# Eight of twelve modulation chunks multiplied and summed on VectorE, and the low-rank gates moved ahead of the second half of the queries

### What does this kernel compute?

```python
mod = jax.nn.silu(c) @ w_mod[i] + b_mod[i]          # (1, 1024) @ (1024, 6144)
sh1, sc1, g1, sh2, sc2, g2 = jnp.split(mod[:, None, :], 6, axis=-1)
h = _modulate(_rmsnorm(x, norm1_g[i]), sh1, sc1)
mod_c = jax.nn.silu(c_ctx) @ w_mod[i] + b_mod[i]    # of this only csh1, csc1 are used
csh1, csc1, cg1, csh2, csc2, cg2 = jnp.split(mod_c, 6, axis=-1)
hc = _modulate(_rmsnorm(ctx, norm1_g[i]), csh1, csc1)
# GLA: q, k, v, r = split(h @ w_in); low = h @ w_ga; z = low @ w_gb + b_g; decay = log_sigmoid(z) / 16
x = x + g1 * y                                      # y: the output of the GLA
h2 = _modulate(_rmsnorm(x, norm2_g[i]), sh2, sc2)   # into the experts
```

### What was edited?

Chunks 4 to 11 are no longer multiplied on TensorE. VectorE multiplies the eight 128 x 512 blocks of a chunk by silu(c), one scalar for each partition, and adds them up (`add_up`, eight passes, each waiting for the one before); the sums over the 128 partitions come from TensorE's four transposes and a reduction over 512 columns on VectorE (`summed_col`). ScalarE's copies of these chunks go. The product for c_ctx, which nothing reads in these chunks, goes as well. The loads of chunks 5 to 11 come in another order and into other slots. On TensorE the low-rank gates are computed after the keys, and their second product after the first half of the queries; all values follow the second half. VectorE interleaves its copies of the values with the scans, which it now runs for one direction as soon as its softplus is there.

```diff
-        FRONT_LOADS = [("k", 2), (4, 0), ("q", 1), (5, 0), ("v0", 2), (6, 0), ("v1", 1), (7, 0), (8, 0), (9, 0), ("r0", 2),
-                       (10, 0), ("r1", 1), (11, 0), (12, 2), (13, 0), (14, 2), (15, 1), ("o0", 0), ("o1", 2), (16, 1),
+        FRONT_LOADS = [("k", 2), (4, 0), ("q", 1), (5, 3), (6, 5), (7, 0), (8, 3), ("v0", 2), (9, 0), ("v1", 1), (10, 0),
+                       (11, 0), ("r0", 2), (12, 0), ("r1", 1), (13, 0), (14, 2), (15, 1), ("o0", 0), ("o1", 2), (16, 1),
                        (17, 4)]
+        SUMMED = range(4, 12)
...
-        SCAN_FILL = [[("v1", 0)], [("v1", 1), ("mod", 10)], [("state", 0)], [("r", 0)], [("r", 1), ("mod", 11)],
-                     [("r", 2), ("mod", 12)], [("r", 3), ("mod", 13)], [("mod", 14), ("mod", 15)]]
+        SCAN_FILL = [[("v1", 0)], [("v1", 1), ("col", 11)], [("state", 0), ("mod", 12)], [("r", 0)], [("r", 1)],
+                     [("r", 2), ("r", 3)], [("mod", 13)], [("mod", 14), ("mod", 15)]]
...
+        def sum_rows(m):
+            return (mod_rows[:, 0, :], mod_rows[:, 1, :], gate_rows[:, 0, 0:512], gate_rows[:, 0, 512:1024])[m % 4]
...
+            def summed_cols(m):
+                pe.wait_ge(mod_summed, m - SUMMED[0] + 1)
+                ps = banks.open(pe, f"col{m}", modcol_ready, m + 1)
+                rows = sum_rows(m)
+                for c in range(4):
+                    mm = pe.transpose(ps[:, c * P:(c + 1) * P], rows[:, c * P:(c + 1) * P], ident)
+                banks.filled(f"col{m}", mm)
...
                 project_T(f"k{h}", "k", [h], 512, hT, k_ready, h + 1, turned=0 if h == 0 else None)
-                if h == 1:
-                    mod(4)
-            mod(5)
-            for g in range(2):
-                project_T(f"q{g}", "q", [2 * g, 2 * g + 1], T, hT, q_ready, g + 1)
-            mod(6)
+                if h >= 2:
+                    summed_cols(h + 2)
...
             banks.filled("low", mm)
-            for t in range(2):
-                project(f"v0_{t}", "v0", 0, 512, t, hT, v_ready, t + 1)
+            summed_cols(6)
+            project_T("q0", "q", [0, 1], T, hT, q_ready, 1)
+            summed_cols(7)
...
                     banks.filled(f"z{h}{z}", mm)
-            for t in range(2, 4):
+            summed_cols(8)
+            project_T("q1", "q", [2, 3], T, hT, q_ready, 2)
+            for t in range(4):
                 project(f"v0_{t}", "v0", 0, 512, t, hT, v_ready, t + 1)
+                if t == 0:
+                    summed_cols(9)
             for t in (2, 3):
-                mod(5 + t)
                 project(f"v1_{t}", "v1", 0, 512, t, hT, v1_ready, V1_AT[t])
-            mod(9)
+                if t == 2:
+                    summed_cols(10)
...
             def fill(ld):
                 name, parts, s, kdim, n = ld
-                if in_slot[s] is not None:
+                if in_slot[s] in SUMMED_NAMES:
+                    sp.wait_ge(mod_summed, SUMMED_NAMES.index(in_slot[s]) + 1)
+                elif in_slot[s] is not None:
                     banks.wait(sp, last_use[in_slot[s]])
...
+            def add_up(m):
+
+                w = weights(dve, f"mod{m}")
+                banks.wait(dve, f"col{m - 4 if m >= 8 else m - 2 if m < 6 else 3}")
+                rows = sum_rows(m)
+                for k in range(KC):
+                    s = silu_c[:, 0, k, 0:1]
+                    if k == 0:
+                        ins = dve.tensor_scalar(rows, w[:, k, :], s, None, ALU.mult)
+                    else:
+                        ins = dve.scalar_tensor_tensor(rows, w[:, k, :], s, rows, ALU.mult, ALU.add)
+                    if k + 1 < KC:
+                        link(ins)
+                ins.then_inc(mod_summed, 1)
+
+            def summed_col(m):
+                ps = banks.wait(dve, f"col{m}")
+                dst = mod1[:, 4 * m:4 * m + 4, 0]
+                link(dve.tensor_reduce(dst, ps[:, :].rearrange("p (c j) -> p c j", c=4), AX.X, ALU.add))
+                dve.tensor_tensor(dst, dst, column("b_mod")[:, 4 * m:4 * m + 4], ALU.add).then_inc(modcol_ready, 1)
...
             turn(0, hT, [(0, T, 0), (T, 512, 1)])
-            mod_col(4)
-            mod_col(5)
...
+            add_up(4)
+            add_up(5)
+            summed_col(4)
+            add_up(6)
+            summed_col(5)
+            add_up(7)
+            summed_col(6)
+            add_up(8)
+            summed_col(7)
             for h in range(HG):
...
-            for t in range(2, 4):
+            summed_col(8)
+            add_up(9)
...
             level_args(0)
+            add_up(10)
+            v0_copy(2)
...
-            mod_col(7)
-            mod_col(8)
+            v0_copy(3)
...
             level_mults(0)
             level_args(1)
+            add_up(11)
+            summed_col(10)
```

More of the change, by code:

```diff
@@ L480, in build @@
         modcol_ready = sem("mod_cols_ready")
+        mod_summed = sem("mod_summed")
         coef_ready = sem("coef_ready")
@@ L568, in build, with rows_by @@
         at_max, at_sink_max, at_den, at_rden, at_sink = 0, 8, 16, 24, 32
+        def rows_by(m):
+            return len([n for n in range(m + 1) if n not in SUMMED])
+        def sum_rows(m):
+            return (mod_rows[:, 0, :], mod_rows[:, 1, :], gate_rows[:, 0, 0:512], gate_rows[:, 0, 512:1024])[m % 4]
         def per_unit(at, u):
@@ L582, in mod_cols @@
             def mod_cols(m):
-                pe.wait_ge(row_ready, m + 1)
+                pe.wait_ge(row_ready, rows_by(m))
                 ps = banks.open(pe, f"col{m}", modcol_ready, m + 1)
@@ L595, in mod @@
                 blk = 0 if m < 12 else 1
-                ps = banks.open(pe, f"row{m}", row_ready, m + 1)
+                ps = banks.open(pe, f"row{m}", row_ready, rows_by(m))
                 for k in range(KC):
@@ L774, in _ @@
                         states()
+                    elif what == "col":
+                        summed_cols(n)
                     else:
@@ L1346, in _ @@
             in_slot = [None] * 8
+            SUMMED_NAMES = [f"mod{m}" for m in SUMMED]
             def fill(ld):
                 name, parts, s, kdim, n = ld
-                if in_slot[s] is not None:
+                if in_slot[s] in SUMMED_NAMES:
+                    sp.wait_ge(mod_summed, SUMMED_NAMES.index(in_slot[s]) + 1)
+                elif in_slot[s] is not None:
                     banks.wait(sp, last_use[in_slot[s]])
@@ L1508, in _, with queries @@
                 act.activation(kT[:, h, :], ps[:, :], ACT.Copy).then_inc(k_ready, 1)
[L1509 to L1512, removed]
+            ps = banks.wait(act, "low")
+            act.wait_ge(low_zeroed, 2)
+            for q in range(4):
+                r = slice(32 * q, 32 * q + GATE_RANK)
+                act.activation(low[r, :], ps[r, :], ACT.Copy).then_inc(low_ready, 1)
+            def queries(g):
                 ps = banks.wait(act, f"q{g}")
@@ L1515, in _ @@
                                scale=float(DK) ** -0.5).then_inc(q_ready, 1)
[L1516 to L1521, removed]
+            queries(0)
             for z in range(2):
@@ L1529, in _ @@
                 act.activation(zt[:, z], zt[:, z], ACT.Ln, bias=ones[:, 0:1]).then_inc(softplus_ready, 1)
+                if z == 0:
+                    queries(1)
             def v1_copy(t):
@@ L1532, in v1_copy @@
                 act.activation(v_sb[:, t, 512:1024], ps[:, :], ACT.Copy).then_inc(v1_ready, 1)
-            mod(7)
             v1_copy(2)
-            mod(8)
             v1_copy(3)
@@ L1582, in _ @@
                                            ACT.Copy).then_inc(state_ready, 1)
-                    else:
+                    elif what == "mod":
                         mod(n)
@@ L2128, in _ @@
             turn(0, hT, [(0, T, 0), (T, 512, 1)])
-            mod_col(4)
-            mod_col(5)
[L2131 to L2138, removed]
+            dve.wait_ge(silu_ready, 4)
+            add_up(4)
[7 more added lines that the diff above has]
+            summed_col(7)
             for h in range(HG):
@@ L2144, in _, with v0_copy @@
                        .then_inc(z_ready, 1)
-            for t in range(2, 4):
+            summed_col(8)
+            add_up(9)
+            def v0_copy(t):
                 ps = banks.wait(dve, f"v0_{t}")
                 dve.tensor_copy(v_sb[:, t, 0:512], ps[:, :]).then_inc(v_ready, 1)
-            mod_col(6)
+            dve.wait_ge(con_rest_in, 16)
+            banks.wait(dve, "z31")
+            link(dve.memset(cum[:, :, :, :, 0:1].rearrange("p z h s o -> p (z h s) o"), 0.0))
             for z in range(2):
@@ L2152, in _ @@
                 link(dve.scalar_tensor_tensor(zg[:, z], zg[:, z], 0.0, zt[:, z], ALU.min, ALU.subtract))
-            dve.wait_ge(con_rest_in, 16)
-            link(dve.memset(cum[:, :, :, :, 0:1].rearrange("p z h s o -> p (z h s) o"), 0.0))
-            for z in range(2):
                 for h in range(HG):
@@ L2159, in _ @@
                                                      ALU.mult, ALU.add)
```

(8 more changed lines are left out.)

### What did one profiled run look like?

How to read it: one execution, slowest core, us unless ns; L and a number is a source line. 1 busy time by engine, 2 the same in 40 slices (tenths; PEclk the granted TensorE clock), 3 DMA queues, 4 the chain that set the end, 5 groups by cost and what they waited for, 6 DMA issues and landing times.

```text
span 1002.4 us, 11949 instructions
## 1 busy us (share of the span) xinstructions
PE 942.2 (94%) x4380; PEld 513.4 (51%) x4381; DVE 373.4 (37%) x838; ACT 308.4 (31%) x700; POOL 31.7 (3%) x54
## 2 busy tenths in 40 slices
PE   3899989999999899997999999999989999999998
PEld 1455446546454335442355446455766456577763
DVE  1200497634271110522122321610855633236452
ACT  3211533332131121342233321311466632125420
POOL 0100200000000000000000002000000000000000
PEclk9999999999999999999999999999989999999999
DMA  9966482489696699899799999414226734423501
GB/s 349 364 212 229 50 314 99 157 297 336 215 365 229 216 334 393 297 396 396 276 398 383 398 396 295 178 48 157 85 84 239 215 93 168 161 91 101 133 19 42
DMA packets 105693, 230.75 MB, mean 230 GB/s; under 512 B 3124, under 2 KB 6504, under 8 KB 105496
## 3 DMA queue, kind: packets, MB, share of 16 engines
q1 hardware_dynamic: 100288, 217.85, 61.5%
q0 software_dynamic: 2208, 7.37, 2.6%
q10 hardware_dynamic: 3128, 4.62, 1.4%
HBM read 224.31 MB, written 5.51 MB: 229 GB/s over the span
## 4 chain that ended last, share of the span: by engine, by line
PE 84%; DVE 5%; ACT 4%; DMA 4%; issue 2%; SPq 1%; ACTq 0%; DVEq 0%
PE bank L633 24%; PE bank L900 12%; PE bank L647 9%; PE bank L913 6%; PE bank L930 4%; PE bank L599 3%; PE bank L1208 3%; DMA arena<-in_w_mod_dram 3%; PE bank L1137 3%; PE bank L1227 2%; PE bank L1218 2%; PE bank L829 1%; PE bank L925 1%; PE bank L762 1%; PE bank L983 1%
## 5 line engine op out<-in xcount | busy, mean ns | idle before, releaser
L633 PE MATMUL bank<-arena 128*128 128x512 f32 (+3 forms) x592 | 236.6, 558 | 1.9 <-DVE arena L2687 1.0
L633 PEld LDWEIGHTS bank<-arena 128*128 128x128 f32 x592 | 111.2, 190 | 117.9 <-issue 109.1
L900 PE MATMUL bank<-arena 128*64 128x512 f32 x512 | 113.0, 593 | 3.4 <-issue 3.4
L647 PE MATMUL bank<-arena 128*128 128x256 f32 (+1 forms) x384 | 99.3, 417 | 2.8 <-ACT arena L1935 1.5
L647 PEld LDWEIGHTS bank<-arena 128*128 128x128 f32 x384 | 72.1, 190 | 30.9 <-issue 21.7
L900 PEld LDWEIGHTS bank<-arena 128*64 128x64 f32 x512 | 38.8, 137 | 73.9 <-issue 73.3
L913 PE MATMUL bank<-arena,con 128*64 128x512 f32 x272 | 65.0, 621 | 4.6 <-ACT con L1838 4.0
L599 PE MATMUL bank<-arena,silu_c 128*32 128x512 f32 x384 | 48.8, 630 | 9.5 <-DMA arena<-in_w_mod_dram 6.7
L1739 ACT ACTIVATE con<-bank 128x256 f32<-128x256 f32 x17 | 6.5, 383 | 137.3 <-PE bank L900 137.3
L2358 DVE TENSOR_TENSOR con<-con,bank 128x256 f32<-128x256 f32 x17 | 7.2, 421 | 109.5 <-ACT con L1743 109.5
L913 PEld LDWEIGHTS bank<-arena,con 128*64 128x64 f32 x272 | 21.4, 143 | 37.6 <-issue 36.5
(11 more groups left out here) (409 smaller groups left out, 1209.8 us busy)
## 6 DMA issues: line engine op xcount, KB each, us to landing
arena<-in_w_gate_e_dram SPq DMA_DIRECT2D x16, 2048.0 KB, 14.0
arena<-in_w_up_e_dram SPq DMA_DIRECT2D x16, 2048.0 KB, 13.6
arena<-in_w_down_e_dram SPq DMA_DIRECT2D x16, 2048.0 KB, 12.4
arena<-in_w_mod_dram SPq DMA_DIRECT2D x12, 2048.0 KB, 12.0
arena<-in_mod_w_dram SPq DMA_DIRECT2D x12, 2048.0 KB, 8.0
arena<-in_ab_w_in_dram SPq DMA_DIRECT2D x7, 2048.0 KB, 9.6
arena<-in_gla_w_in_dram SPq DMA_DIRECT2D x6, 2048.0 KB, 11.1
arena<-in_cd_w_in_dram SPq DMA_DIRECT2D x6, 2048.0 KB, 7.9
```

What stands on the lines that cost most here:

```text
L633: mm = pe.matmul(ps[:, 0:n], lhs[:, k, tile * P:(tile + 1) * P], w[:, k, c0:c0 + n], start=(k == 0), stop=(k == kd_ - 1))
L647: mm = pe.matmul(ps[:, i * n:(i + 1) * n], w[:, k, c * P:(c + 1) * P], rhs[:, k, 0:n], start=(k == 0), stop=(k == KC - 1))
L900: mm = pe.matmul(up_b[64 * j:64 * j + 64, :], h[:, k, :], blocks[:, g + n:u + n + 1:u - g, :], start=(k == 0), stop=(k == KC - 1), tile_po ...
```

### How fast was the old version?

| | before |
|---|---|
| time, median of 3 | 1003.01 us (1002.25 to 1006.51) |
| profiled execution, span | 1002.4 us |
| PE busy | 942.2 us (94%) |
| DVE busy | 373.4 us (37%) |
| ACT busy | 308.4 us (31%) |
| chain that ended last | PE 84%, DVE 5%, ACT 4%, DMA 4% |

### Did it help?

The edit cost 0.55% of the run time.

| | before | changed |
|---|---|---|
| time, median | 1002.84 us (10 executions, 1001.58 to 1007.88) | 1008.2 us (10 executions, 1003.32 to 1015.28) |
| ratio | | 1.0055, 95% interval 1.0033 to 1.0076 |
| profiled execution: time, span | span 1002.4 us | 1003.32 us, span 1001.2 us |
| PE busy | 942.2 us | 930.5 us |
| DVE busy | 373.4 us | 421.2 us |

The change made the kernel about half a per cent slower. The profiled execution of the changed kernel is the shortest of its ten; the spread goes with the clock granted to TensorE, whose mean was 0.984 in that execution and 0.975 in the longest one. In the profile the loss is small: the read-out of the linear attention (line 792 before, 811 after) began at 229.05 us before and begins at 230.96 us now. So the question is where some 17 us of expected gain went in the first 230 us.

A forecast was written before the change was run, and what follows sets the result against it. TensorE was taken to bound the stretch: 15.4 us of products removed, plus 4.5 us of waits gone, minus 3 us given back, about 17 us saved. Forecast 986 us, 980 to 995 in 8 of 10 cases.

The forecast's parts named there:

- The products off TensorE: Chunks 4 to 11 on TensorE: 1.92 us of products a chunk removed, 15.4 us for eight; the four transposes a chunk stay.
- Decays should be ready while TensorE still has 10 us of values to multiply: Gates' product some 25 us earlier; most of TensorE's 3.5 us idling goes, including 1.7 us before the keys' transposes.
- Chunk 11's sum gives back 2 to 3 us: Chunk 11's 5.6 us on VectorE, between level 1's arguments and products, covered only by a 6.9 us projection: TensorE waits.
- The sums of chunks 4 to 8 between about 40 and 76 us, "as fast as their weights land": VectorE, idle then, sums these chunks in 28 us, about 5.6 us a chunk at 0.68 us a pass.
- The waits for the weights of chunks 8 and 9: On TensorE: about 1 us of waiting for chunk 8's weights was to go; chunk 9 was not named.
- the levels after the first hid VectorE: Later levels, after level 1: claimed to keep VectorE's work hidden, no size given.
- the rest of the kernel shifted along: Expert loads follow buffers that come free with TensorE, so they were to shift along; no size given.
- The other way that the prediction named: VectorE's sums come late, TensorE waits 20 us for chunks 5 to 8 and levels: about 1008 us; slower given 0.04.

### Why was the prediction wrong?

The prediction was 986 us: eight chunks' products leave TensorE, VectorE has idle time for their sums, the decays from the earlier gates are ready in time, and only 2 to 3 us are given back. The measured median was 1008.2 us against 1002.84 us before.

**Main cause.** Two places in the order of work turned the saved time into waits of TensorE: 5.1 us ahead of the transposes of the decayed keys and 8.25 us ahead of the first scores, and the instructions behind each wait ran at about half speed. With ScalarE's exponentials of the decays put ahead of two copies of values, and VectorE's reduction of chunk 10 put ahead of chunk 11's sum, and nothing else altered, the kernel took 993.0 us, 15.2 us less than as changed and 1.2% less than before. So the sums on VectorE do pay; the two orders ate the gain, and they make up 15.2 of the 22 us by which the prediction missed.

**The products off TensorE: right.** Their records fell from 208 to 80 and from 25.0 to 9.6 us, 15.4 us as predicted.

**"Decays should be ready while TensorE still has 10 us of values to multiply": the step that failed first.** The arguments of the keys' decay were indeed ready, at 114.4 us, 22 us ahead of the end of the values at 136.5 us. But the exponentials stand behind the copies of the last two value tiles in ScalarE's list, and those tiles are the very last that TensorE projects before it needs the result. ScalarE sat idle for 30.8 us ahead of the two copies, VectorE for 13.8 us behind them, and TensorE then waited 5.1 us instead of 1.7 us. The same order stood in the kernel before; it cost little there because the arguments were late as well (138.4 us, with the last copy at 139.5 us). Computing something earlier helps only if the next engine's list lets it go on. The Trainium skill's page "PSUM — Partial Sum Buffer", section "Engine vs sequencer instructions", says that the queues of ScalarE and VectorE are strictly first in, first out; the trace agrees, with an exponential that started 22.6 us after its arguments were written. With the exponentials moved alone, that wait was zero and the kernel took 1003.16 us.

**Chunk 11's sum gives back 2 to 3 us: right place, wrong mechanism and size.** The prediction saw the 6 us between the arguments of level 1 and its products. The wait came one level earlier: the scores of level 0 needed the PSUM bank (one of eight buffers for TensorE's products, which the program takes in turn) in which chunk 10's transposes lay, and VectorE reduced them only behind chunk 11's sum. Level 0's operands were ready at 146.6 us, and TensorE began at 155.9 us, after an idle time of 8.25 us. With the reduction moved ahead alone, the wait was 2.03 us and the kernel took 1002.3 us. The rotation of the banks is a dependence that no data flow shows: it was in the order of the bank openings and was not read off there.

**The sums of chunks 4 to 8 between about 40 and 76 us, "as fast as their weights land": mis-sized.** They ran from 47.6 to 84.9 us, and the second product of the gates began 21.8 us earlier than before, not 25 us. VectorE in the changed kernel (start, duration, idle time before):

```profile
47.59 0.49 DVE L2110 TENSOR_SCALAR mod_rows<-arena,silu_c 128x512 f32<-128x512 f32 x1 [8.39 <-issue]
48.12 5.48 DVE L2112 SCALAR_TENSOR_TENSOR mod_rows<-arena,silu_c,mod_rows 128x512 f32<-128x512 f32 x7
58.37 0.48 DVE L2110 TENSOR_SCALAR mod_rows<-arena,silu_c 128x512 f32<-128x512 f32 x1 [4.77 <-DMA arena<-in_w_mod_dram]
```

Chunk 5's weights were awaited for 4.8 us while the DMA engines were fully busy (371 GB/s between 40 and 60 us), so the loads set the pace there. A chunk also took 6.0 us instead of 5.6 us: a pass took 0.75 us and not the 0.68 us of the row from which it was estimated, and started 0.79 us after the one before. TensorE therefore waited 2.33 us for chunk 6's sum, and the first half of the queries behind it took 8.47 us where the second half took 7.07 us. It waited a further 1.33 us for a bank:

```profile
85.77 1.12 PE L723 MATMUL bank<-arena 48*128 48x512 f32 x2 [1.33 <-DVE mod L2121]
```

This is the rotation of the banks again: the last product of the gates took the bank of chunk 7's transposes, which VectorE reduces only behind chunk 8's sum. These early waits were 5.1 us in the profile of the kernel with both orders mended. There the read-out began at 220.05 us, 9.0 us earlier than before and not 17 us: from 30 us up to that point TensorE was busy 12.5 us less and not 15.4 us, and idle 3.5 us more where 1.5 us less was expected. The early waits and the clock behind them are the likely reason why it took 993.0 us and not 986 us; that was not tried by itself.

**The clock: left out of the prediction.** Behind the waits TensorE ran at about half speed: the keys' transposes took 3.68 us instead of 1.97 us and the scores of level 0 3.76 us instead of 2.05 us. With both orders mended, the same instructions took 1.91 and 2.02 us. This makes a wait cost more than its length. It also goes with the spread: over ten executions of the changed kernel the mean granted clock ran from 0.975 to 0.984 and the time from 1015.28 to 1003.32 us, while 19 executions of the kernel before had 0.986 to 0.996. The profiled pair differs by only 1.9 us at the end of the stretch, and the medians by 5.4 us; in which stretch the other executions lost the rest stays open, as only one of each kernel has a trace.

**The other steps held.** The waits for the weights of chunks 8 and 9, 1.5 us before, went, the levels after the first hid VectorE, and the rest of the kernel shifted along: from the read-out to the end it took 770.2 us against 773.4 us before.

**The other way that the prediction named.** It was sums that come late, so that TensorE waits 20 us for chunks 5 to 8 and for the levels, with about 1008 us. That this met the time is luck. The waits at chunks 6 and 7 were only 3.7 us of the 17.0 us of waits, the long wait at the levels was for a bank and not for late operands, and 20 us on top of the forecast of 986 us make 1006 us.

### What carries over to other kernels?

When work is moved from the limiting engine to another, read the list of every engine in the chain, not only the sums of busy time: for each result that comes earlier, look at what stands ahead of its next consumer, and for each buffer that the limiting engine takes in rotation, look at what its last reader must do first. An engine that idles shortly before it becomes the limit (here VectorE, 6 us busy of 20, then 19.3 of 20) was the sign of such an order here. Short waits of TensorE are dearer than they look, since the instructions behind them may run at half the clock.

### What did the runs show of the hardware?

A wait of TensorE of 5 to 8 us brought the granted clock down to its lower level (1.2 of 2.4 GHz): between 156 and 160 us, right behind the wait of 8.25 us, the changed kernel's clock was 0.50 with TensorE busy all the time; between 141 and 145 us, behind the wait of 5.08 us, it was 0.50 too.

```profile
141.00:145.00 4.00, 3.46 (x16) 3.46 (x17) 4.00 (x5) 3.48 (x4) 0.00 (x0) 0.50 0.00 0
148.00:156.00 8.00, 0.12 (x1) 0.15 (x1) 7.72 (x13) 1.91 (x1) 0.00 (x0) 0.61 0.00 0
156.00:160.00 4.00, 4.00 (x17) 3.77 (x18) 3.62 (x5) 0.92 (x2) 0.00 (x0) 0.50 0.98 321
```

Waits of 1.69 and 0.52 us between 142 and 156 us in the kernel with both orders mended left it at 1.00 (mean from 140 to 160 us). An earlier one of 3.00 us in the same kernel, at 83 us, some 12 us behind one of 2.05 us, did not: the mean clock was 0.78 between 88 and 96 us, with TensorE busy throughout.

```profile
84.00:88.00 4.00, 1.83 (x2) 0.50 (x2) 3.93 (x7) 0.00 (x0) 0.00 (x0) 0.58 0.47 177
88.00:96.00 8.00, 8.00 (x32) 6.82 (x32) 7.79 (x14) 5.18 (x4) 6.80 (x12) 0.78 0.63 70
```

The length of a wait alone does not decide it. Ahead of chunk 6's transposes TensorE waited 2.51 us in the kernel with only the exponentials moved, and the 32 matmuls behind took 8.76 us, with the clock at 0.50 between 74 and 76 us. With only the reduction of chunk 10 moved it waited 2.50 us there, and the same matmuls took 7.07 us at a clock of 1.00.

The Trainium skill's page "TensorE: Matmul & The Clock Gate", section "What's actually happening", describes half speed as the engine's resting state, from which activity releases it; the rows above agree with it, as do the keys' transposes at 3.68 us behind a wait of 5.08 us, against 1.97 us in the kernel before.
